# A four-layer hybrid decoder: order of the first transfers, of attention's filler units, of the output units, and of the last tile's norm

**Profile.** The page is one execution under the profiler, slowest core; times in us unless marked ns, Lnnn a source line. Parts: engine busy times, 40 slices in busy tenths (PEclk is TensorE's granted clock), DMA queues, the critical chain, the costliest instruction groups (busy, mean ns, idle before and its releaser), DMA issues.

```text
span 3081.2 us, 45337 instructions; the slowest of 8 cores (3062.6 to 3081.2 us)
## 1 busy us (share of the span) xinstructions
PE 2956.8 (96%) x16749; PEld 1439.7 (47%) x16749; DVE 2026.0 (66%) x2222; ACT 1631.6 (53%) x2636; POOL 614.3 (20%) x507
## 2 busy tenths in 40 slices
PE   6999879999999999999999999999999987999997
PEld 3666534444444444444444444444466653444443
DVE  3455568749758888659658695685645556875963
ACT  4455575446534554446546644565456557544652
POOL 0000004304300014304300242242000000430430
PEclk9999999999999999999999999999999999999999
DMA  5211014534544654434453544445221101444463
GB/s 145 42 22 32 15 27 76 86 65 77 85 79 69 101 92 77 85 67 81 79 86 62 88 77 80 72 76 86 42 42 22 32 15 31 77 82 69 80 133 93
DMA packets 50904, 211.42 MB, mean 69 GB/s; under 512 B 5888, under 2 KB 6016, under 8 KB 49664
## 3 DMA queue, kind: packets, MB, share of 16 engines
q0 software_dynamic: 46080, 191.39, 36.6%
q1 hardware_dynamic: 3744, 15.03, 1.5%
q10 hardware_dynamic: 864, 2.10, 0.2%
HBM read 391.47 MB, written 8.39 MB: 130 GB/s over the span
## 4 chain that ended last, share of the span: by engine, by line
PE 87%; DVE 4%; ACT 4%; issue 2%; DMA 2%; DVEq 0%; ACTq 0%; SPq 0%; POOLq 0%
PE PS L641 39%; PE PS L675 20%; PE PS L736 9%; PE PS L745 6%; PE PS L836 3%; PE PS L617 2%; PE PS L784 2%; PE PS L875 2%; PE PS L767 1%; PE PS L706 1%; PE PS L601 1%; DVE TB L1430 1%; DMA X<-xT 1%; DVE TB L1491 1%; ACT SQ L1095 0%
## 5 line engine op out<-in xcount | busy, mean ns | idle before, releaser
L641 PE MATMUL PS<-XN,WB 128*128 128x512 bf16 x5632 | 1221.0, 379 | 8.5 <-DVE TB L1353 5.8
L641 PEld LDWEIGHTS PS<-XN,WB 128*128 128x128 bf16 x5632 | 551.0, 98 | 675.0 <-issue 12.7
L675 PE MATMUL PS<-BIG,WB 128*128 128x512 bf16 x2816 | 613.7, 379 | 0.0
L1353 DVE SCALAR_TENSOR_TENSOR TB<-PS,DWV,TB 128x1023 f32<-128x1023 f32 x352 | 450.6, 1280 | 197.8 <-ACT TB L1013 190.8
L1605 POOL TENSOR_TENSOR BIG<-TB 128x1024 bf16<-128x1024 f32 x176 | 435.9, 2477 | 683.1 <-ACT TB L988 617.2
L1356 DVE SCALAR_TENSOR_TENSOR TB<-PS,DWV,TB 128x1022 f32<-128x1022 f32 x352 | 451.0, 1281 | 37.5 <-DVE TB L1353 0.9
L675 PEld LDWEIGHTS PS<-BIG,WB 128*128 128x128 bf16 x2816 | 275.6, 98 | 332.2
L1013 ACT ACTIVATE TB<-PS,DWV 128x1024 f32<-128x1024 f32 (+1 forms) x352 | 390.1, 1108 | 0.1
L736 PE MATMUL PS<-XN,WB 128*128 128x512 bf16 x1536 | 369.7, 386 | 13.3 <-DVE XN L1269 4.7
L1319 DVE TENSOR_TENSOR TB<-TB 128x512 f32<-128x512 f32 x114 | 78.8, 691 | 269.9 <-ACT TB L973 269.7
L1011 ACT ACTIVATE TB<-PS,HC,DWV 128x1 f32<-128x1 f32 x352 | 104.3, 346 | 234.3 <-PE PS L641 229.3
(11 more groups left out here) (102 smaller groups left out, 2492.0 us busy)
## 6 DMA issues: line engine op xcount, KB each, us to landing
WB<-wup POOLq DMA_DIRECT2D x176, 512.0 KB, 5.2
WB<-wdn POOLq DMA_DIRECT2D x64, 704.0 KB, 6.6
WB<-wqkv POOLq DMA_DIRECT2D x24, 768.0 KB, 8.0
WB<-cwin POOLq DMA_DIRECT2D x16, 768.0 KB, 7.5
WB<-cwout POOLq DMA_DIRECT2D x16, 512.0 KB, 5.7
WB<-pwout POOLq DMA_DIRECT2D x16, 512.0 KB, 5.3
X<-xT SPq DMA_DIRECT2D x4, 1024.0 KB, 28.4
yT<-X SPq DMA_DIRECT2D x4, 1024.0 KB, 13.2
```

Source lines behind the costliest of these rows:

```text
L641: ins = e.matmul(PS[2 * s3 + tt], lhsT=WB[:, lo:lo + 128], rhs=XN[:, xo:xo + 512], start=(kc == 0), stop=(kc == 7))
L675: ins = e.matmul(PS[BK[("dn", l, t, m)]], lhsT=WB[:, lo:lo + 128], rhs=BIG[:, io:io + 512], start=(n == 0), stop=(n == 21))
L1353: e.scalar_tensor_tensor(out=TB[:, o + 1:o + 1024], in0=ps[:, 0:1023], scalar=DWV[:, dwo + 1:dwo + 2], in1=TB[:, o + 1:o + 1024], op0=ALU. ...
```

**Timings so far.**

| what | value |
|---|---|
| three timed runs | 3080.64, 3193.75, 3210.59 us |
| median | 3193.75 us |
| profiled execution | 3082.74 us, span 3081.2 us (slowest of 8 cores, 3062.6 to 3081.2 us) |
| granted TensorE clock, mean of a core | 0.992 to 0.996 |
| TensorE (PE) busy | 2956.8 us, 96% of the span |
| VectorE (DVE) busy | 2026.0 us, 66% |
| ScalarE (ACT) busy | 1631.6 us, 53% |
| GpSimd (POOL) busy | 614.3 us, 20% |
| chain that ended last | PE 87%, DVE 4%, ACT 4%, issue 2%, DMA 2% |

**Task.**

```python
for i in range(4):
    h = rms_norm(x, norm_g[i, 0])
    h = mixer(i % 3)(h)              # 0: attention, 1: short conv, 2: pooling
    x = x + rms_norm(h, norm_g[i, 1])
    h = conv_ffn(rms_norm(x, norm_g[i, 2]), w_up[i], w_dw[i], w_down[i])
    x = x + rms_norm(h, norm_g[i, 3])

def dilated_attention_mixer(x, w_qkv, w_o):
    # three head groups (window, dilation): (128, 1), (512, 4), (2048, 16); 8 heads of 64 each
    # per group: scores of 128-query blocks against previous and current key block,
    # softmax, values; the groups are merged by their softmax denominators
    return merged @ w_o              # 512 -> 1024

def conv_ffn(x, w_up, w_dw, w_down):
    h = causal_depthwise_conv(x @ w_up, w_dw)     # 3 taps
    g, u = jnp.split(h, 2, axis=-1)
    return (jax.nn.silu(g) * u) @ w_down
```

**Change tried.**

1. The first transfers: the first weight block is issued once channels 4 and 5 of X's tile 0 are there, the second and third once parts of tile 1 are; tile 1 follows channels 6 and 7 of tile 0, and tiles 2 and 3 follow the second weight block.
2. The filler projection units of passes 1 to 3 and of passes 9 and 10 are dealt out in another way (four value units of pass 10 are computed in pass 10 instead of pass 9).
3. In the last pass the last value sum is evicted ahead of the first post-norm, the post-norm pieces and the squares take other places, and the last denominator and mix come later.
4. Output units 4 to 7 of tile 3 alternate with the first four up units; the scaled evictions of units 5 to 7 of tile 1 move from ScalarE to VectorE (`by_vector`).
5. In the last down projection the three last units of tile 3 are computed in two halves of 256 positions, each with its own sum, root, post-norm and stores; tile 2's root comes before them.

```diff
@@ -167,10 +167,14 @@
     out += [("pj", 0, ("v", b)) for b in range(4)]
-    fill = {0: [(2, u) for u in per_pass(2)[6:]], 1: [(3, u) for u in per_pass(3)], 2: [(4, u) for u in per_pass(4)[:6]], 3: [(4, u) for u in per_pass(4)[6:]],
-            10: [(11, u) for u in per_pass(11)[:6]]}
-    for k in range(4, 10):
+    qk3, v3 = [(3, u) for u in per_pass(3)[:8]], [(3, u) for u in per_pass(3)[8:]]
+    four = [(4, u) for u in per_pass(4)]
+    fill = {0: [(2, u) for u in per_pass(2)[6:]], 1: qk3, 2: v3 + four[:4], 3: four[4:]}
+    for k in range(4, 9):
         fill[k] = [(k + 1, u) for u in per_pass(k + 1)]
+    fill[9] = [(10, u) for u in per_pass(10) if u[0] == "q"]
+    fill[10] = [(10, u) for u in per_pass(10) if u[0] == "v"] + [(11, u) for u in per_pass(11)[:6]]
@@ -191,6 +195,8 @@
         at = [int((i + 0.5) * 2 * n / len(f)) for i in range(len(f))]
+        if k == 10:
+            at = [0, 1, 2, 3, 5, 7, 9, 11, 13, 15]
@@ -247,13 +253,13 @@
     out += o(0, 7) + q1(0, 5) + qk(7) + [("den", k, 2)] + o(1, 0) + q1(0, 6, 7) + v(1, 0) + [("mix", k, 2)] + pv(6)
-    out += o(1, 1) + q1(1, 0) + p(0, 0) + pv(7) + o(1, 2) + q1(1, 1) + [("den", k, 3)] + p(0, 1) + [("first",)]
-    out += o(1, 3) + q1(1, 2) + [("mix", k, 3)] + squares(0, 0, 1)
-    out += o(1, 4) + q1(1, 3) + sums(0, 0, 1) + p(0, 2)
-    out += o(1, 5) + q1(1, 4) + squares(0, 2, 3) + p(0, 3)
-    out += o(1, 6) + q1(1, 5) + sums(0, 2, 3)
-    out += o(1, 7) + q1(1, 6) + squares(0, 4, 5)
+    out += o(1, 1) + q1(1, 0) + pv(7) + p(0, 0) + o(1, 2) + q1(1, 1) + p(0, 1) + [("first",)]
+    out += o(1, 3) + q1(1, 2) + p(0, 2)
+    out += o(1, 4) + q1(1, 3) + squares(0, 0, 1) + p(0, 3)
+    out += o(1, 5) + q1(1, 4) + sums(0, 0, 1) + [("den", k, 3), ("mix", k, 3)]
+    out += o(1, 6) + q1(1, 5) + squares(0, 2, 3)
+    out += o(1, 7) + sums(0, 2, 3) + q1(1, 6) + squares(0, 4, 5)
@@ -262,9 +268,14 @@
     out += o(3, 0) + q1(2, 7) + v(1, 2) + a(1, 0)
-    for m in range(1, 6):
-        out += o(3, m) + q1(3, m - 1) + (a(1, m) if m < 4 else [])
+    for m in range(1, 4):
+        out += o(3, m) + q1(3, m - 1) + a(1, m)
     return out
+def by_vector(l, j, t, m):
+    return l % 3 == 0 and j == 1 and (t == 0 or (t, m) in ((1, 5), (1, 6), (1, 7)))
@@ -390,9 +401,8 @@
             if h and nxt is None:
-                d[h].post(l, 3, 2, [(0, 14), (1, 14), (2, 15)], root=13)
-                for m in range(7):
-                    d[h].put(2 * m + 2 if m < 5 else m + 9, ("Q", l, 3, 3, m))
+                for m in range(5):
+                    d[h].put(2 * m + 2, ("Q", l, 3, 3, m))
...
@@ -600,6 +620,17 @@
                     *T.up("pe", ("sqm", l, j, t, c), ("st",) + k))
+            def last_sum(c, x):
+                k = (3, 3, 3)
+                if c == 0:
+                    take(6 + x, "act", ("rs",) + k + (x,))
+                u = k + (c,) if c < 5 else k + (c, x)
+                w.wait_ge(*T.at("act", ("sqo",) + u))
+                o = 256 * x if c < 5 else 0
+                e.matmul(PS[6 + x][:, 0:256], lhsT=ONES[:, :], rhs=SB512[QB[u]][:, o:o + 256], start=(c == 0), stop=(c == 7)).then_inc(
+                    *T.up("pe", ("sqm",) + u, ("st",) + k + (x,)))
@@ -642,20 +673,18 @@
                 first = l % 3 == 0 and h == 0
+                if first:
+                    for n, (q, tt) in enumerate(((0, 0), (1, 0), (0, 1), (1, 1))):
+                        tile(q, tt)
+                        BK[("pr", l, 3, 4 + n)] = 7
+                        attn_out(l, 3, 4 + n)
+                        square_sum(l, 1, 3, 3 + n)
                 for i in range(22):
                     for wh in range(2):
-                        q = 2 * i + wh
-                        if not first or q > 2:
-                            tile(q, 0)
-                        elif q == 0:
-                            for x in range(3):
-                                tile(x, 0)
-                        tile(q, 1)
-                        if first and i == 0:
-                            BK[("pr", l, 3, 6 + wh)] = 7
-                            attn_out(l, 3, 6 + wh)
-                            square_sum(l, 1, 3, 5 + wh)
+                        if not first or i:
+                            tile(2 * i + wh, 0)
+                            tile(2 * i + wh, 1)
@@ -675,8 +704,36 @@
                         ins.then_inc(*T.up("pe", ("dn", l, t, m), ("w", wn)))
+                def half(m, x, ks):
+                    wn, woff = wo[m]
+                    if ks[0] == 0:
+                        take(mm_bank(("dn", 3, 3, m, x)), "act", ("sqo", 3, 3, 3, m, x))
+                    for n in ks:
+                        lo = woff + n * 128
+                        io = n * 1024 + 512 + 256 * x
+                        ins = e.matmul(PS[BK[("dn", 3, 3, m, x)]][:, 0:256], lhsT=WB[:, lo:lo + 128], rhs=BIG[:, io:io + 256], start=(n == 0), stop=(n == 21))
+                    if n == 21:
+                        ins.then_inc(*T.up("pe", ("dn", 3, 3, m, x), ("w", wn)))
                 for n, (m, tt) in enumerate(DOWN):
                     t = 2 * h + tt
+                    if l == 3 and h and n == 13:
+                        half(5, 0, range(22))
+                        side([("M", 3, 3, 2)])
+                        half(6, 0, range(22))
+                        last_sum(5, 0)
+                        half(7, 0, range(22))
+                        last_sum(6, 0)
+                        half(5, 1, range(8))
+                        last_sum(7, 0)
+                        half(5, 1, range(8, 22))
+                        half(6, 1, range(22))
+                        last_sum(5, 1)
+                        half(7, 1, range(22))
+                        last_sum(6, 1)
+                        last_sum(7, 1)
+                        return
@@ -697,7 +754,7 @@
                 wn, woff = wo_at[m // 4]
-                ps = take(BK[("pr", l, t, m)], "act" if t else "dve", ("sqo" if t else "hs", l, 1, t, m))
+                ps = take(BK[("pr", l, t, m)], *(("dve", ("hs", l, 1, t, m)) if by_vector(l, 1, t, m) else ("act", ("sqo", l, 1, t, m))))
...
@@ -955,7 +1011,7 @@
                 w.wait_ge(*T.at("pe", key))
-                if not (l % 3 == 0 and j == 1 and t == 0):
+                if not by_vector(l, j, t, m):
@@ -972,6 +1028,32 @@
+            def half(m, x):
+                k = (3, 3, 3)
+                go = 15 * 8
+                ps = PS[BK[("dn", 3, 3, m, x)]][:, 0:256]
+                r = 2 + qring[0] % 4
+                qring[0] += 1
+                QB[k + (m, x)] = r
+                hold(("s", r), "pe", ("sqm",) + k + (m, x))
+                w.wait_ge(*T.at("pe", ("dn", 3, 3, m, x)))
+                e.activation(out=SB512[r][:, 0:256], in_=ps, func=AF.Square).then_inc(*T.up("act", ("sqo",) + k + (m, x)))
+                e.activation(out=hs(3, 3, 3, m)[:, 256 * x:256 * x + 256], in_=ps, func=AF.Copy, scale=GV[:, go + m:go + m + 1]).then_inc(
+                    *T.up("act", ("hs",) + k + (m, x)))
+            def half_root(x):
+                k = (3, 3, 3)
+                if x == 0:
+                    i = rn[0] % 2
+                    RS[k] = rs(i)
+                    hold(("rs", i), "dve", ("post", 3, 3, 3, 3, 1))
+                r = RS[k][:, 256 * x:256 * x + 256]
+                w.wait_ge(*T.at("pe", ("st",) + k + (x,)))
+                e.activation(out=r, in_=PS[6 + x][:, 0:256], func=AF.Ln, scale=1.0 / 1024.0, bias=EPS).then_inc(*T.up("act", ("rs",) + k + (x,)))
+                w.wait_ge(*T.at("act", ("rs",) + k + (x,)))
+                e.activation(out=r, in_=r, func=AF.Exp, scale=-0.5).then_inc(*T.up("act", ("rstd",) + k + (x,)))
...
@@ -1024,6 +1111,16 @@
                     t = 2 * h + tt
+                    if l == 3 and h and n == 13:
+                        e.activation(out=TM[:, 0:1], in_=ONES[:, 0:1], func=AF.Ln).then_inc(*T.up("act", "table2"))
+                        root(3, 3, 2)
+                        for x in range(2):
+                            half(5, x)
+                            half(6, x)
+                            half(7, x)
+                            half_root(x)
+                        return
@@ -1218,10 +1315,9 @@
                     down(l, h)
-            root(3, 3, 3)
             for k in (1, 3):
-                w.wait_ge(*T.at("dve", ("post", 3, 3, 3, k)))
-                e.dma_start(out=flat(yT, 2 * k, 3, 2), in_=flat(X, 2 * k, 3, 2)).then_inc(*T.up("ost2", "y", by=16))
+                w.wait_ge(*T.at("dve", ("post", 3, 3, 3, k, 1)))
+                e.dma_start(out=half2(yT, k, 1), in_=half2(X, k, 1)).then_inc(*T.up("ost2", "y", by=16))
...
@@ -1448,15 +1544,15 @@
                     e.tensor_scalar(out=DST[:, 128:256], in0=IOTA[:, :], scalar1=0.0, scalar2=128.0, op0=ALU.min, op1=ALU.add).then_inc(*T.up("dve", ("dist", l)))
-                def first_tile(m):
-                    if m == 0:
+                def scaled(t, m):
+                    if (t, m) == (0, 0):
...
```

(60 more changed lines are left out.)

**Forecast.** The prediction took TensorE to bound the kernel, busy 2956.8 of 3081.2 us. Its terms, 5 + 6 + 5 + 2.5 = 18.5 us, taken from 3080.64 us gave 3062 us, with a range of 3042 to 3077 us.

**After the run.** Change in run time: -0.68%.

The changed kernel takes 3059.0 us against 3080.5 us (medians of undisturbed runs; in some executions all cores of a die run slower, whatever the kernel, and those are left out here and below). The ratio is 0.9932, 95% interval 0.9915 to 0.9949: 0.7% faster, and the 3062 us of the prediction were close. The single steps were not: the start gave half of what was forecast, the output units two and a half times as much, and the filler units (projection work dealt between the scores of a pass) gave theirs in another way than was argued.

What follows compares the result with a forecast made beforehand.

Steps and rivals of the forecast that it cites:

- The start: Kernel start: holding back X's last two tiles lets projections start 4 to 5 us earlier, most surviving; 5 us.
- The scores: Scores of two attention layers: four moved projection units fill TensorE's waits for VectorE's additions; 3 us per layer, 6 in all.
- The output units: Attention layers' output units: up units between the last four, three evictions leaving ScalarE; 2.5 us per layer, 5 in all.
- The tail: Kernel end, bound by VectorE: tile 2's sum 3 us earlier, halves give back about 1 us, stores end sooner; net 2.5 us.
- The strongest way to the other side: Pass losing four units bound by exponentials (about 8 us per layer), first weight block late, nothing won at outputs: 3088 us.

**Why the prediction was right or wrong.**

The kernel became 0.7% faster, 3059.0 instead of 3080.5 us, where 3062 us was forecast. The main cause is the end of the two attention layers: the stages of output units and first up units lost 6.6 and 6.0 us, 12.6 of 22.1 us on the mean of the eight cores. Most of that is the new order inside the last pass. Alone in the old kernel it gave 6.1 us (0.9981, 0.9970 to 0.9992), and 7.5 us in these stages; taken back from the new one, together with three evictions, it cost 6.0 us. It let the last value sum pass the post-norm on VectorE, so that ScalarE no longer stood 1.62 us before a denominator with an output unit's eviction behind it.

**The start, 5 us forecast, 2.3 us measured: this step failed in what it said would survive.** It was argued that with half of X no longer ahead of the third weight block the projections start 4 to 5 us earlier, and that most of this survives. The block did land earlier, at 36.5 instead of 41.2 us on the mean of the eight cores, and the projections that use it began 3.5 us earlier (38.0 instead of 41.5 us). The first block, held back, landed at 20.6 instead of 15.3 us, and yet the first projection began at 20.8 instead of 22.5 us: it had waited 3.3 us for its norm, and now waits up to 8.8 us for weights. What the prediction left out is the half of X that was put off. The squares of its first tile on ScalarE waited for it until 41.4 to 45.4 us, an eviction of a value unit stood behind them, and TensorE waited 0.7 to 2.6 us for that eviction on six of the eight cores, 1.3 us on the mean of all. TensorE also spent 3.4 us at half clock in this stage instead of 1.7 us. At the first scores 2.3 us were left. No run took this part alone; this is read from the two traces.

**The scores, 6 us forecast, 4.3 us measured: the size was near, the mechanism wrong.** It was said that four projection units moved into the next pass fill the 20.4 us of waits for VectorE's additions. Those waits rose to 26.0 us in total, and PE's idle time from scores to output units went from 16.5 and 16.6 to 16.8 and 17.5 us. What changed is how the idle time lies: the three waits of 1.9, 1.3 and 1.9 us that ended within 12 us in pass 10 became 1.4, 1.4 and 1.2 us with a little more between them, and one wait of 2.3 us near 170 us went away. The half-clock stretches behind both vanished (4.7 and 4.3 us in these stages, to none), and with them 2.4 and 1.9 us. With the old fillers alone put back, idle time stayed (16.6 us) while 5.1 and 5.5 us of half clock and 2.7 and 2.3 us of time came back; with the old fillers a core took 278.9 us for this stage with no stretch of 3.4 us, 280.5 us with one and 282.1 us with two. With the old order kept and only zeros multiplied in the three waits, the half clock there went away and the stages were 0.8 and 1.3 us shorter, half of the half-clock time taken away. The prediction had no term for the clock at all. The Trainium skill, "TensorE: Matmul & The Clock Gate", section Terms, puts the penalty of a throttled stretch at its length times one minus the granted share, so half of it here; in the scores these runs agree (1.6 us for each stretch of 3.4 us).

**The output units, 5 us forecast, 12.6 us measured: this step was mis-sized.** The term was built on the 15.5 us that sums of squares wait for ScalarE's squares of X, the longest of which are at the load of X and are no part of the output units, and on up units between the outputs and three evictions that leave ScalarE. The alternation with up units is worth 2.8 us in the changed kernel: with the outputs' old places alone put back, it took 3061.2 us. Beside the old order inside the last pass it gave 5.5 us in these stages, so the two parts take away some of the same waits. The larger part, the order inside the last pass, had no term in the sum, though the trace had it in its chain: post-norm, value sum, denominator, eviction, sum of squares. The three evictions that moved to VectorE are worth about 2.3 us: two kernels that differ in these stages by them alone lie so far apart. Here the clock was a small cause by itself. With zeros multiplied in front of seven sums of squares of each layer, the old kernel kept its clock up there and took 3078.8 against 3079.3 us; its stages were 0.1 and 0.7 us shorter, 1.0 us in layer 0 without two cores that waited for late weights. By the same section of the Trainium skill, "TensorE: Matmul & The Clock Gate", section Terms, the 5.9 us at half clock would have cost 3.0 us in each layer, an estimate. The measurement gives less, though some of the zeros stood behind the waits or ended after them, up to 1.5 us at a place, so that the full price was not measured. ScalarE, busy 9.82 of 10 us right behind the stretch, bounds it: it had waited 1.33 us for TensorE there. With the new order alone 1.9 of 4.0 us in layer 0 are idle time, the rest shorter matmuls.

**The tail, 2.5 us forecast, 2.8 us measured.** It was said that VectorE binds it, that its post-norms start 3 us earlier, that halves give 1 us back, and that smaller stores save a little. The trace shows the post-norms 3.2 us earlier against the last sum, 0.9 us longer, and 0.4 us less at the store. No run took this part alone.

**The strongest way to the other side did not come.** It was that a pass which gives up four units is then bound by its exponentials, and that the first weight block, held behind half of X, comes late (it waits for channels 4 and 5 of X's first tile, not for half of X). No stage became slower by more than 0.1 us, and the first projection did not start later. That the sum of 18.5 us came within 3 us of the 21.5 us measured is luck in part: a start that was 2.7 us too large and scores 1.7 us too large stood against outputs that were 7.6 us too small.

**What to carry to other kernels.**

When an engine's work is reordered, sum its idle time and its time at half clock apart: waits of the same total cost less when they are drawn apart, as a part of the price is paid by the matmuls that follow. Where another engine sets the pace, a better clock on TensorE is largely given back as a wait. Filler work only fills a wait if it is issued ahead of it; behind it, it is new work. At the seam of two stages, look for a short operation that stands in its queue behind one that waits, and follow it over the engines to the one that matters; that was the largest gain here. And before a transfer is put off, follow it to its first user and to what stands behind that user in its queue.

**What the runs showed of the hardware.**

TensorE's clock fell to its half level for 3.4 us behind three waits of 1.9, 1.3 and 1.9 us that ended within about 12 us, none of them long, in layer 0 on all eight cores of the kernel before, and in layer 3 on seven; with the waits at 1.4, 1.4 and 1.2 us, after, it did on none. Behind a single wait of 2.3 us (near 170 us) it fell on three of eight cores of the kernel before, and on seven of the same kernel with zeros further on, so there the same wait has one outcome or the other. In the scores such a stretch cost 1.6 us each time. Matmuls whose data are all zeros held the clock up as well as real ones, at 0.22 us each: fourteen in 3.1 us in front of a sum of squares. The Trainium skill, "TensorE: Matmul & The Clock Gate", section "HAM oscillation — how this bites in real kernels", tells of waits that drop the clock again in each turn of a loop; these traces show the clock dropping behind short waits in single places of a kernel that is 96% busy.
